# Moving eight modulation groups of the last layer from a feed-forward into an attention stage

## The chip, the cores and the metric

The kernel runs on one core of one Trainium2 chip. The metric is the device time of one execution in microseconds (us), the median of several runs. The engines are named as the profile names them: PE (matrix products), PEld (its weight loads), DVE (vector), ACT (scalar), SP (issues the weight loads from HBM). Times in the trace count from the first instruction.

## The reference, cut to what matters

Two blocks of two layers each run one after the other on 512 tokens of width 1024, in float32. The change touches the second block's modulation vectors. They depend only on two conditioning vectors `c` and `c_ctx`, so they can be computed at any time before they are used:

```
mod   = silu(c)     @ ada_w[i] + ada_b[i]     # 1024 -> 6144, for layer i = 0, 1 of the second block
mod_c = silu(c_ctx) @ ada_w[i] + ada_b[i]
shift_m, scale_m, gate_m, shift_f, scale_f, gate_f = split(mod, 6)
h = rmsnorm(x, norm_mix_w[i]) * (1 + scale_m) + shift_m
x = x + gate_m * mixer(h);   x = x + gate_f * swiglu(modulated norm of x)
```

Order of stages: first block (mixer, memory attention, convolutional feed-forward; then the same again for its second layer), second block layer 0 (`ab_mixer`, which contains the neighbourhood attention; swiglu), layer 1 (`cd_mixer`, swiglu). Layer 1's shift and scale are first needed when layer 0 is almost over.

## The kernel before, in words

**Weights.** SP streams weight chunks from HBM in one written order (`weight_plan`). Ordinary chunks (1 MB) go through two raw buffers; ACT rounds each into `w_hi` and DVE subtracts into `w_lo`, and PE makes three products from them (L355, L356, L357). A stage splits the first chunk of the next stage at its end (`hi_until`, `lo_until`). `stream(end)` issues up to two ordinary chunks past the end of the stage, but an "aside" chunk only if it lies before `end`.

**Modulation.** `ada_w` of a layer is 6144 columns: 12 groups ("fours") of four chunks of 128 columns (512 KB each). The chunks are used raw, without a split, from four side slots. A group is: 32 small products on PE (`mod_blocks`, L3077; 64 records in the trace), a copy of the 128x128 result by ACT (L3133), a transpose on PE (`mod_turn`, L3089), and an addition of the bias by DVE into `modT` (L3159). At the end DVE turns scales into gains with four small operations (L3203). `conv_ffn` spreads the 12 groups of layer 0 over the first convolutional feed-forward and the 12 of layer 1 over the second, between the halves of its 22 column steps (`MOD_AT`). The first four groups of the order `FOURS` hold the gates, the other eight shift and scale.

**Neighbourhood attention.** `ab_mixer` projects u, v, q and k, and calls `attention_pairs` with the name "na": 16 units (4 head pairs x 4 query tiles), then "cx" with 8 smaller units for the context. In unit u PE does, in this order: the products of the main scores of u (banks 0 and 1; it waits until DVE has read those of u-1), the side scores of u (banks 2 and 3, columns 0 to 255), the transposes of u-2 (L2305, three groups of four in two banks), and the mixing of u-3 (L2319, L2322). One semaphore, raised after the side scores, tells DVE and ACT that unit u is ready. DVE then adds the bias table (L2342) and takes the maximum (L2348); ACT copies the side scores (L2412), copies the first transposes of u-2 out of their bank (L2386) and exponentiates u-1 (L2396). After every fourth unit DVE takes out the result of a head pair (L2367), and the mixing of the next pair waits for it. SP issues nothing in this stage, since `stream` is called with end 0. The output projection `out_both` follows ("abo"); its first weight chunk was split before the attention began.

The order of the work on each engine is the order of the code; semaphores alone hold it back.

Of the kernel before, what the change touches and what calls it, by code (L numbers as in the profile page):

```python
# [26 lines left out]
P = 128  # L27
D = 1024
KD = D // P
# [10 lines left out]
RING = 2  # L40
ASIDE = 4
SLOT = 2048
BCOLS = SLOT // KD
# [92 lines left out]
class Kernel:  # L136


    def __init__(self, nc, ctx, ins, out):
# [19 lines left out]
        self.w_hi = sb("w_hi", [P, 2, SLOT], F32R)  # L159
        self.w_lo = sb("w_lo", [P, 2, SLOT], F32R)  # L160
        base = nc.sbuf_base
        self.arena = sb("arena", [P, ARENA])
# [16 lines left out]
        self.ps = ctx.enter_context(nc.psum_tensor("ps", [P, 8, BANK], F32))  # L179
        self.landed = [ctx.enter_context(nc.semaphore(f"weights_landed_{i}")) for i in range(RING + ASIDE)]  # L180
        self.chunks, self.issued = [], 0
        self.slot_of, self.before_in_slot, self.last_in_slot, self.turn = [], [], {}, 0
        self.nth, self.whole, self.turn_aside = [], [], 0
        self.signals, self.latest, self.entry, self.lane = {}, {"main": {}, "lane": {}}, {}, None
# [4 lines left out]
        self.block = ctx.enter_context(nc.Block())  # L189
        self.slot_total = [0] * (RING + ASIDE)  # L190
        self.target = []
# [40 lines left out]

    def add_chunk(self, kt, cols, srcs, aside=False):

        c = len(self.chunks)
        if aside:
# [11 lines left out]
        self.slot_total[s] += 16 * len(srcs)  # L248
        self.target.append(self.slot_total[s])
        self.chunks.append((kt, cols, srcs))  # L250

    def raw_chunk(self, i):
        kt, cols, _ = self.chunks[i]
        s = self.slot_of[i]
        at = 2 * KD * SEQ + (s - RING) * KD * P
        slot = self.raw[:, s, 0:kt * cols] if s < RING else self.scratch_sb[:, at:at + kt * cols]
        return slot.rearrange("p (k n) -> p k n", k=kt)
# [6 lines left out]
    def wait_landed(self, eng, i):  # L264
        eng.wait_ge(self.landed[self.slot_of[i]], self.target[i])

    def stream(self, sp, end):

        while self.issued < min(end + RING, len(self.chunks)):
            i = self.issued  # L270
            before = self.before_in_slot[i]
            if self.slot_of[i] >= RING:
                if i >= end:
                    break
                if before is not None:
                    sp.wait_ge(*self.chunk_used[before])
            elif before is not None:
                sp.wait_ge(self.split_lo, self.nth[before] + 1)
            at = 0
            for src in self.chunks[i][2]:  # L280
                n = src.shape[-1]
                sp.dma_start(self.raw_chunk(i)[:, :, at:at + n], src).then_inc(self.landed[self.slot_of[i]], 16)
                at += n
            self.issued += 1
# [205 lines left out]
def weight_plan(k):  # L490
# [39 lines left out]
    for l in range(2):  # L530
        if l == 0:
            mix(I["ev_w_in"][0], [("hg_qf", 2048, 3072, 0), ("hg_v", 3072, 3584, 1), ("ret_v", 1024, 1536, 1),
                                  ("ret_qk", 0, 1024, 0), ("hg_g", 3584, 4096, 0), ("ret_g", 1536, 2048, 0)])
            begin("ev_out")
            by_quarters(I["ev_w_out"][0], KD, ks=(4, 0))
        else:
            mix(I["od_w_in"][0], [("od_qk", 0, 2048, 0), ("od_v", 2048, 3072, 1)])
            begin("od_out")
            by_quarters(I["od_w_out"][0], KD)
        mix(I["xa_w_q"][l], [(f"xa_q{l}", 0, D, 0)])  # L540
        mix(I["xa_w_kv"][l], [(f"xa_k{l}", 0, D, 0), (f"xa_v{l}", D, 2 * D, 1)])
        begin(f"xa_o{l}")
        by_quarters(I["xa_w_o"][l], KD)
        gate, up = I["ffn_w_in"][l][:, 0:D_FF], I["ffn_w_in"][l][:, D_FF:2 * D_FF]
        modulation = tiles(I["ada_w_2"][l])
        for m in range(KF):
            first[f"ffn_in{l}", m] = len(k.chunks)
            k.add_chunk(KD, 2 * P, [tiles(x)[:, :, m * P:(m + 1) * P] for x in (gate, up)])
            for four in (f for f in range(12) if MOD_AT[f] // 2 == m):
                first[f"ada{l}", four] = len(k.chunks)  # L550
                for x in range(4):
                    at = 4 * FOURS[four] + x
                    k.add_chunk(KD, P, [modulation[:, :, at * P:(at + 1) * P]], aside=True)
# [1702 lines left out]

def attention_pairs(k, name, units, wide, scores, table, v_of, out_of, bufs, end=0):

# [76 lines left out]
    def _(dve):  # L2335
        def largest(u):
# [44 lines left out]
    def _(act):  # L2381
# [639 lines left out]


def conv_ffn(k, W, l):

# [30 lines left out]
    for i in range(48):  # L3055
        k.chunk_used[block_chunk(i)] = s_block(i // 4 + 1)
# [7 lines left out]
    def _(pe):  # L3064
# [26 lines left out]
        def turn_gates():  # L3091
            pe.wait_ge(*s_modT(5))
            for which in range(2):
# [4 lines left out]
        for m in range(KF):  # L3098
            k.wait_split(pe, chunk(m))
            w = k.split_chunk(chunk(m))  # L3100
            for half, sem in ((0, s_gate), (1, s_up)):
# [12 lines left out]
                scales.tensor(pe, 2 * m + half)  # L3114
                for four in range(12):
                    if MOD_AT[four] + 3 == 2 * m + half:
                        mod_turn(four)
                for four in range(12):
                    if MOD_AT[four] == 2 * m + half:
                        mod_blocks(four)  # L3120
# [4 lines left out]
    def _(act):  # L3125
        k.hi_until(act, chunk(0) + 1)
        done = 0
        for m in range(KF + 1):
            while done < 12 and MOD_AT[done] < 2 * m:
                act.wait_ge(*s_block(done + 1))  # L3130
# [21 lines left out]
    def _(dve):  # L3152
# [12 lines left out]
        for m in range(KF + 1):  # L3165
            while done < 12 and MOD_AT[done] + 3 < 2 * m:
                mod_add(done)
# [32 lines left out]
        for base, name in ((8, f"nm{l}"), (32, f"nf{l}")):  # L3200
            for i in range(2):
                x = modT[:, base:base + 8, i]
                dve.scalar_tensor_tensor(x, x, 1.0, k.col(name, 0, 8), ALU.add, ALU.mult).then_inc(*s_modT.up(1))  # L3203

    k.loading(s_stored(32))
    k.bank_free, k.h_ready = {5: s_rows(11), 6: s_rows(12), 7: s_modT(12)}, {}
    for m in range(KF):
# [175 lines left out]
def ab_mixer(k, W):  # L3383
# [634 lines left out]
```

## Time and profile before

| | us |
|---|---|
| runs | 3445.39, 3447.53, 3448.63 |
| median | 3447.53 |
| profiled execution | 3449.23 |
| its span, first to last instruction | 3447.4 |
| PE busy | 3249.3 (94%) |
| DVE busy, ACT busy | 1532.9 (44%), 1146.4 (33%) |
| mean granted PE clock | 0.98 of full speed |

A busy share says how much of the span an engine has records for; PE's records overlap, and their ends are modelled, so starts are the safer reading. What a change is worth is read from the stage that it touches. The second convolutional feed-forward runs from about 1410 to 1690 us, the neighbourhood attention from 2025.9 to 2123, the output projection of `ab_mixer` begins at 2156.7.

### The profile page before, as it was taken

Reading aid. Unit: us, or ns where it says so; the run is one execution under the profiler, and the core shown is the slowest. Engines: PE = TensorE matmul, PEld = TensorE weight load, DVE = VectorE, ACT = ScalarE, POOL = GpSimd, SP = SyncE. Lnnn points to the kernel's source line nnn. Section 1 sums busy time; section 2 is a strip of 40 time slices with the busy share of each in tenths; the row PEclk is TensorE's granted clock in tenths of the full one; section 3 lists DMA queues with packets and bytes.
Section 4 is the critical chain, followed back from the end, with each engine's and each line's share of the span. In section 5 each row is a group of like instructions: output and inputs, shape, how many; then the busy total and the mean of one; then the engine's idle time right before and its main releaser. Section 6 shows DMA issues by size and latency. Waiting matters only on the chain. (4 is left out here: it accounts for less than half of the span.)

```text
span 3447.4 us, 41132 instructions
## 1 busy us (share of the span) xinstructions
PE 3249.3 (94%) x17456; PEld 2654.7 (77%) x17456; DVE 1532.9 (44%) x2127; ACT 1146.4 (33%) x1707; POOL 1.2 (0%) x6
## 2 busy tenths in 40 slices
PE   8886999999999899999998987999999999989998
PEld 6765888888776688888887865788888877578876
DVE  5743645554343564555423355522223544442233
ACT  4314453222325445322224235431112443342222
POOL 0000000000000000000000000000000000000000
PEclk9998999999999999999999999999999999999999
DMA  4211325773241032577422300322222332033332
GB/s 143 64 56 62 111 74 153 186 187 123 73 125 62 25 98 85 142 187 186 127 90 71 93 13 5 118 62 70 65 62 98 122 121 80 5 107 98 98 101 77
DMA packets 418150, 329.55 MB, mean 96 GB/s; under 512 B 23464, under 2 KB 358888, under 8 KB 417712
## 3 DMA queue, kind: packets, MB, share of 16 engines
q1 hardware_dynamic: 401872, 317.66, 31.1%
q10 hardware_dynamic: 16096, 9.26, 1.1%
q8 instruction: 139, 2.28, 0.3%
q14 instruction: 43, 0.35, 0.0%
HBM read 324.74 MB, written 2.15 MB: 95 GB/s over the span
## 5 line engine op out<-in xcount | busy, mean ns | idle before, releaser
L314 DVE TENSOR_TENSOR w_lo<-raw,w_hi 128x1024 fp32r<-128x1024 f32 (+1 forms) x494 | 570.3, 1196 | 802.9 <-ACT w_hi L302 797.1
L302 ACT CAST w_hi<-raw 128x1024 fp32r<-128x1024 f32 (+1 forms) x494 | 484.2, 1030 | 1037.2 <-PE ps L357 779.0
L355 PE MATMUL ps<-slots,w_hi 128*128 128x512 f32 (+1 forms) x1680 | 663.4, 395 | 59.1 <-DVE arena L861 27.4
L357 PE MATMUL ps<-slots,w_lo 128*128 128x512 f32 (+1 forms) x1680 | 643.5, 383 | 0.0
L356 PE MATMUL ps<-slots,w_hi 128*128 128x512 f32 (+1 forms) x1680 | 643.1, 383 | 0.0
L355 PE MATMUL ps<-hT_hi,w_hi 128*128 128x512 f32 (+2 forms) x1360 | 485.8, 357 | 12.6 <-DVE w_lo L314 4.0
L356 PE MATMUL ps<-hT_lo,w_hi 128*128 128x512 f32 (+2 forms) x1360 | 480.3, 353 | 0.0
L357 PE MATMUL ps<-hT_hi,w_lo 128*128 128x512 f32 (+2 forms) x1360 | 479.5, 353 | 0.0
L355 PEld LDWEIGHTS ps<-slots,w_hi 128*128 128x128 f32 x1680 | 317.5, 189 | 135.6 <-issue 54.0
L356 PEld LDWEIGHTS ps<-slots,w_hi 128*128 128x128 f32 x1680 | 317.8, 189 | 65.2 <-issue 7.1
L357 PEld LDWEIGHTS ps<-slots,w_lo 128*128 128x128 f32 x1680 | 317.4, 189 | 62.2
L355 PEld LDWEIGHTS ps<-hT_hi,w_hi 128*128 128x128 f32 (+1 forms) x1360 | 257.6, 189 | 54.6 <-issue 15.0
L355 PE MATMUL ps<-w_hi,hT_hi 128*128 128x512 f32 x712 | 283.8, 399 | 13.5 <-DVE hT_lo L1255 5.9
L356 PEld LDWEIGHTS ps<-hT_lo,w_hi 128*128 128x128 f32 (+1 forms) x1360 | 257.8, 190 | 36.2 <-issue 1.5
L357 PEld LDWEIGHTS ps<-hT_hi,w_lo 128*128 128x128 f32 (+1 forms) x1360 | 257.5, 189 | 35.5
L356 PE MATMUL ps<-w_lo,hT_hi 128*128 128x512 f32 x712 | 278.9, 392 | 0.0
L357 PE MATMUL ps<-w_hi,hT_lo 128*128 128x512 f32 x712 | 278.6, 391 | 0.0
L3884 DVE TENSOR_TENSOR arena<-arena,ps 128x512 f32<-128x512 f32 (+1 forms) x66 | 39.6, 600 | 435.7 <-ACT arena L3867 435.7
L3867 ACT ACTIVATE arena<-ps 128x512 f32<-128x512 f32 (+1 forms) x66 | 34.8, 528 | 472.8 <-PE ps L357 472.8
L355 PEld LDWEIGHTS ps<-w_hi,hT_hi 128*128 128x128 f32 x712 | 134.8, 189 | 45.0 <-issue 16.3
L356 PEld LDWEIGHTS ps<-w_lo,hT_hi 128*128 128x128 f32 x712 | 134.9, 189 | 29.8 <-issue 2.3
L357 PEld LDWEIGHTS ps<-w_hi,hT_lo 128*128 128x128 f32 x712 | 134.7, 189 | 28.2
(386 smaller groups left out, 3503.7 us busy)
## 6 DMA issues: line engine op xcount, KB each, us to landing
scratch_sb<-in_ada_w SPq DMA_DIRECT2D x96, 512.0 KB, 6.4
raw<-in_ffn_w_in SPq DMA_DIRECT2D x88, 512.0 KB, 7.3
raw<-in_ffn_w_down SPq DMA_DIRECT2D x30, 1024.0 KB, 5.0
raw<-in_ffn_w_gate SPq DMA_DIRECT2D x44, 512.0 KB, 4.0
raw<-in_ffn_w_up SPq DMA_DIRECT2D x44, 512.0 KB, 5.3
raw<-in_ffn_w_out SPq DMA_DIRECT2D x20, 1024.0 KB, 5.0
raw<-in_ev_w_in SPq DMA_DIRECT2D x16, 1024.0 KB, 5.3
raw<-in_xa_w_kv SPq DMA_DIRECT2D x16, 1024.0 KB, 5.2
```

What stands on the lines that cost most here:

```text
L302: act.copy(self.split_chunk(c)[0][:, half], self.raw_chunk(c)[:, half]).then_inc(self.split_hi, 1)
L314: ins = dve.tensor_tensor(lo[:, half], self.raw_chunk(c)[:, half], hi[:, half].bitcast(F32), ALU.subtract)
L355: pe.matmul(out, w[0], x[0], start=first, stop=False)
L356: pe.matmul(out, w[0], x[1], start=False, stop=False)
L357: return pe.matmul(out, w[1], x[0], start=False, stop=last)
L3867: act.activation(sil[:, m % 2, span(part)], gate_of(m, part), ACT.Silu).then_inc(*s_silu.up(1))
L3884: dve.tensor_tensor(act_t[:, m, span(part)], sil[:, m % 2, span(part)], up_of(m, part), ALU.mult).then_inc(*s_product.up(1))
```

## The change

Layer 1's groups 4 to 11 leave the second convolutional feed-forward. Their 32 chunks stand in SP's order behind the weights of `ab_mixer`'s input projections and ahead of those of its output projection. They land in eight new slots, `spare_raw`, that lie over `w_hi` and `w_lo`; so SP first joins all engines' earlier work. The object `LateModulation` puts a group into each pair of units of "na": in the even unit the small products stand between main scores and side scores, and ACT's copy behind the copy of the side scores; in the odd unit the transpose stands at the same place on PE, and DVE's addition behind the maximum. Gains of layer 1 are finished by DVE in unit 15. In `conv_ffn` all loops over groups run to `nf` in place of 12. The diff, cut to its core:

```diff
+        self.spare_raw = nc.alloc_sbuf_tensor_at("spare_raw", [P, 4 * SLOT], F32, offset=nc.sbuf_base - 16 * SLOT)
...
-            for four in (f for f in range(12) if MOD_AT[f] // 2 == m):
+            for four in (f for f in range(12 if l == 0 else 4) if MOD_AT[f] // 2 == m):
...
                                     ("ab_v", 2048, 2560, 1)])
+            first["ada_late"] = len(k.chunks)
+            modulation = tiles(I["ada_w_2"][1])
+            for four in range(4, 12):
+                for x in range(4):
+                    at = 4 * FOURS[four] + x
+                    k.add_chunk(KD, P, [modulation[:, :, at * P:(at + 1) * P]], spare=True)
             for name in ("mix_out0", "mix_out0_side"):
...
     @block.sync
     def _(sp):
+        if late:
+            k.join(sp, "pe", "dve", "act", "pool")
         k.stream(sp, end)
...
                 if u:
                     pe.wait_ge(*s_side(u))
+                if late:
+                    late.free(pe, u)
+                    late.tensor(pe, u)
...
             dve.tensor_reduce(sm(0, u), src, AX.X, ALU.max, negate=True).then_inc(*s_negmax.up(1))
+            if late:
+                late.vector(dve, u)
...
                 act.copy(both(L[:, u % 2], ALL)[:, :, SEQ:ALL], xbanks(u)).then_inc(*s_side.up(1))
+                if late:
+                    late.scalar(act, u)
...
+def finish_gains(k, dve, l, s_modT):
+    for base, name in ((8, f"nm{l}"), (32, f"nf{l}")):
+        for i in range(2):
+            x = k.modT[l][:, base:base + 8, i]
+            dve.scalar_tensor_tensor(x, x, 1.0, k.col(name, 0, 8), ALU.add, ALU.mult).then_inc(*s_modT.up(1))
...
+class LateModulation:
+    def __init__(self, k, first, rows):
+        self.k, self.first, self.rows = k, first, rows
+        self.s_block, self.s_rows, self.s_fold, self.s_modT = stage_sems(
+            k, "ada_late", "pe:mod_block", "act:mod_rows", "pe:mod_fold", "dve:modT")
+        for i in range(32):
+            k.chunk_used[first + i] = self.s_block(i // 4 + 1)
+        self.block, self.turned = k.ps[:, 2, SIDE:SIDE + P], k.ps[:, 3, SIDE:SIDE + P]
+    def free(self, pe, u):
+        four = u // 2
+        if u % 2 == 1 and four < 8:
+            pe.wait_ge(*self.s_rows(four + 1))
+        elif 0 < four < 9:
+            pe.wait_ge(*self.s_modT(four))
+    def tensor(self, pe, u):
+        k, four = self.k, u // 2
+        if four >= 8:
+            return
+        if u % 2 == 0:
+            k.wait_landed(pe, self.first + 4 * four + 3)
+            for kk in range(KD):
+                for x in range(4):
+                    ins = pe.matmul(self.block[32 * x:32 * x + 32], k.conditions[:, kk],
+                                    k.raw_chunk(self.first + 4 * four + x)[:, kk], start=kk == 0, stop=kk == KD - 1)
+            ins.then_inc(*self.s_block.up(1))
+        else:
+            pe.transpose(self.turned, self.rows[:, four % 2], k.ident).then_inc(*self.s_fold.up(1))
+    def scalar(self, act, u):
+        four = u // 2
+        if u % 2 == 0 and four < 8:
+            act.wait_ge(*self.s_block(four + 1))
+            if four >= 2:
+                act.wait_ge(*self.s_fold(four - 1))
+            act.copy(self.rows[:, four % 2], self.block).then_inc(*self.s_rows.up(1))
+    def vector(self, dve, u):
+        four = u // 2
+        if u % 2 == 1 and four < 8:
+            at = 4 * FOURS[4 + four]
+            dve.wait_ge(*self.s_fold(four + 1))
+            dve.tensor_tensor(self.k.modT[1][:, at:at + 4], ap(self.turned, 0, [[32, 4], [1, 2]]),
+                              ap(self.k.col("adab1", at, 4), 0, [[1, 4], [0, 2]]), ALU.add).then_inc(*self.s_modT.up(1))
+            if four == 7:
+                dve.wait_ge(*self.s_modT(8))
+                finish_gains(self.k, dve, 1, self.s_modT)
...
     modT = k.modT[l]
+    nf = 12 if l == 0 else 4
     for m in range(KF):
...
-        dve.wait_ge(*s_modT(12))
...
+        dve.wait_ge(*s_modT(nf))
+        if l == 0:
+            finish_gains(k, dve, l, s_modT)
...
     L, Pb, PT, recips = H(2, 2 * ALL), H(3, 2 * ALL), H(2, 2 * TALL, P), H(2, SEQ)
+    late = LateModulation(k, W["ada_late"], H(2, P))
...
-                    lambda h, kt: v[:, kt, h * 64:(h + 1) * 64], lambda p: q[:, p, 0:SEQ], (L, Pb, PT, diag, recips))
+                    lambda h, kt: v[:, kt, h * 64:(h + 1) * 64], lambda p: q[:, p, 0:SEQ], (L, Pb, PT, diag, recips), end=W["mix_out0"], late=late)
```

## Rows read from the trace of the kernel before

**Rows 1.** Busy time by window: the second convolutional feed-forward, then the attention's units.

```profile
core 0: us, PE busy (x) PEld busy (x) DVE busy (x) ACT busy (x) POOL busy (x), PEclk, DMA share, GB/s
1440.00:1700.00 260.00, 260.00 (x1771) 214.06 (x1771) 143.57 (x194) 63.72 (x84) 0.00 (x0) 1.00 0.69 183
2029.00:2123.00 94.00, 79.36 (x760) 56.83 (x760) 67.40 (x83) 58.71 (x117) 0.00 (x0) 0.96 0.01 1
```

**Rows 2.** Timeline of PE in the feed-forward, around one group (start, duration).

```profile
1511.65 0.39 PE L357 MATMUL ps<-slots,w_lo 128*128 128x512 f32 x1
...
1517.10 0.40 PE L357 MATMUL ps<-slots,w_lo 128*128 128x512 f32 x1
...
1517.53 1.96 PE L3077 MATMUL ps<-scratch_sb,conditions 128*32 128x128 f32 x64
1519.41 0.50 PE L355 MATMUL ps<-slots,w_hi 128*128 128x512 f32 x1
...
1519.98 0.39 PE L357 MATMUL ps<-slots,w_lo 128*128 128x512 f32 x1
```

**Rows 3.** Timeline, one unit of the attention on three engines (idle before, releaser).

```profile
2049.30 1.56 PE L3416 MATMUL ps<-arena 64*128 64x512 f32 x8
...
2050.91 0.59 ACT L2412 COPY scratch_sb<-ps 128x512 f32<-128x512 f32 x1 [1.67 <-PE ps L3416]
...
2051.54 0.59 ACT L2386 COPY scratch_sb<-ps 128x512 f32<-128x512 f32 x1
...
2052.17 1.75 DVE L2348 TENSOR_REDUCE stat<-scratch_sb 128x2 f32<-128x1536 f32 x1
...
2052.27 0.63 PE L2305 MATMUL ps<-perms_sb,scratch_sb 128*128 128x128 f32 x4 [0.39 <-ACT scratch_sb L2386]
...
2054.51 1.56 PE L3416 MATMUL ps<-arena 64*128 64x512 f32 x8
```

**Rows 4.** Timeline, SP and PE: the feed-forward's first four modulation chunks and their use.

```profile
1428.22 3.79 SPq L282 DMA_DIRECT2D scratch_sb<-in_ada_w  x4
...
1437.86 1.95 PE L3077 MATMUL ps<-scratch_sb,conditions 128*32 128x128 f32 x64 [1.61 <-issue]
```

**Rows 5.** Timeline, the attention's first units on ACT, PE and DVE.

```profile
2023.64 1.56 ACT L771 COPY arena<-ps 128x512 f32<-128x512 f32 x3 [14.26 <-PE ps L357]
...
2025.85 2.57 PE L3416 MATMUL ps<-arena 64*128 64x512 f32 x8 [2.24 <-ACT arena L771]
...
2028.45 1.22 DVE L2342 TENSOR_TENSOR scratch_sb<-ps,arena 128x1024 f32<-128x1024 f32 x1 [2.92 <-PE ps L3416]
...
2029.73 2.93 PE L3416 MATMUL ps<-arena 64*128 64x512 f32 x8 [1.32 <-DVE scratch_sb L2342]
```

**Rows 6.** Windows, columns as in group 1: after the attention's start, after a long wait.

```profile
2025.80:2033.00 7.20, 5.50 (x16) 2.32 (x16) 3.27 (x3) 0.88 (x2) 0.00 (x0) 0.53 0.00 0
...
2156.60:2162.40 5.80, 5.73 (x14) 4.55 (x15) 5.43 (x4) 2.14 (x2) 0.00 (x0) 0.50 0.95 325
```

**Rows 7.** One line's or tile's instructions: ACT's copy, DVE's addition, the gains (min/median/max).

```profile
L3133 ACT COPY arena<-ps x24: 248/268/269, 570.9 to 1671.6; 128x128 f32<-128x128 f32 x24
...
L3159 DVE TENSOR_TENSOR modT<-ps,cols x12: 158/159/167, 1461.4 to 1688.2; 128x8 f32<-128x8 f32 x12
L3203 DVE SCALAR_TENSOR_TENSOR modT<-modT,cols x4: 160/161/163, 1689.6 to 1689.8; 128x8 f32<-128x8 f32 x4
```

**Rows 8.** Timeline at a change of head pair: DVE's take-out, PE's wait.

```profile
2064.26 0.68 DVE L2367 TENSOR_TENSOR arena<-ps,scratch_sb 128x512 f32<-128x512 f32 x1
...
2065.08 1.53 PE L2319 MATMUL ps<-scratch_sb,arena 128*64 128x128 f32 x24 [1.77 <-DVE arena L2367]
```

**Rows 9.** Timeline at the start of the output projection: DVE and PE.

```profile
2154.13 2.29 DVE L1564 TENSOR_TENSOR hT_lo<-arena,hT_hi 128x2048 fp32r<-128x2048 f32 x1 [2.09 <-ACT hT_hi L1514]
...
2156.34 2.35 DVE L314 TENSOR_TENSOR w_lo<-raw,w_hi 128x1024 fp32r<-128x1024 f32 x2
2156.67 0.77 PE L355 MATMUL ps<-w_hi,hT_hi 128*128 128x512 f32 x1 [5.50 <-DVE hT_lo L1564]
```

More of the change, by code:

```diff
@@ L41 @@
 ASIDE = 4
+SPARE = 8
 SLOT = 2048
@@ L179, in __init__ @@
         self.ps = ctx.enter_context(nc.psum_tensor("ps", [P, 8, BANK], F32))
-        self.landed = [ctx.enter_context(nc.semaphore(f"weights_landed_{i}")) for i in range(RING + ASIDE)]
+        self.landed = [ctx.enter_context(nc.semaphore(f"weights_landed_{i}")) for i in range(RING + ASIDE + SPARE // 4)]
         self.chunks, self.issued = [], 0
         self.slot_of, self.before_in_slot, self.last_in_slot, self.turn = [], [], {}, 0
-        self.nth, self.whole, self.turn_aside = [], [], 0
+        self.nth, self.whole, self.turn_aside, self.turn_spare = [], [], 0, 0
         self.signals, self.latest, self.entry, self.lane = {}, {"main": {}, "lane": {}}, {}, None
@@ L189, in __init__ @@
         self.block = ctx.enter_context(nc.Block())
-        self.slot_total = [0] * (RING + ASIDE)
+        self.slot_total = [0] * (RING + ASIDE + SPARE // 4)
         self.target = []
@@ L228, in col, with add_chunk @@
         return self.cols[:, a:a + n]
-    def add_chunk(self, kt, cols, srcs, aside=False):
+    def add_chunk(self, kt, cols, srcs, aside=False, spare=False):
         c = len(self.chunks)
-        if aside:
+        if spare:
+            s = RING + ASIDE + self.turn_spare
+            self.turn_spare = (self.turn_spare + 1) % SPARE
+            self.nth.append(None)
+        elif aside:
             s = RING + self.turn_aside
@@ L247, in add_chunk, with landing @@
         self.last_in_slot[s] = c
-        self.slot_total[s] += 16 * len(srcs)
-        self.target.append(self.slot_total[s])
+        self.slot_total[self.landing(s)] += 16 * len(srcs)
+        self.target.append(self.slot_total[self.landing(s)])
         self.chunks.append((kt, cols, srcs))
+    def landing(self, s):
+        return s if s < RING + ASIDE else RING + ASIDE + (s - RING - ASIDE) // 4
     def raw_chunk(self, i):
@@ L254, in raw_chunk @@
         s = self.slot_of[i]
-        at = 2 * KD * SEQ + (s - RING) * KD * P
-        slot = self.raw[:, s, 0:kt * cols] if s < RING else self.scratch_sb[:, at:at + kt * cols]
+        aside, spare = (s - RING) * KD * P, (s - RING - ASIDE) * KD * P
+        if s < RING:
+            slot = self.raw[:, s, 0:kt * cols]
+        elif s < RING + ASIDE:
+            slot = self.scratch_sb[:, 2 * KD * SEQ + aside:2 * KD * SEQ + aside + kt * cols]
+        else:
+            slot = self.spare_raw[:, spare:spare + kt * cols]
         return slot.rearrange("p (k n) -> p k n", k=kt)
@@ L264, in wait_landed @@
     def wait_landed(self, eng, i):
-        eng.wait_ge(self.landed[self.slot_of[i]], self.target[i])
+        eng.wait_ge(self.landed[self.landing(self.slot_of[i])], self.target[i])
     def stream(self, sp, end):
@@ L281, in stream @@
                 n = src.shape[-1]
-                sp.dma_start(self.raw_chunk(i)[:, :, at:at + n], src).then_inc(self.landed[self.slot_of[i]], 16)
+                sp.dma_start(self.raw_chunk(i)[:, :, at:at + n], src).then_inc(self.landed[self.landing(self.slot_of[i])], 16)
                 at += n
@@ L2254, in attention_across, with attention_pairs @@
     return [(k.slot(homes[m]), s_lo(m + 1)) for m in range(chunks * heads)]
-def attention_pairs(k, name, units, wide, scores, table, v_of, out_of, bufs, end=0):
+def attention_pairs(k, name, units, wide, scores, table, v_of, out_of, bufs, end=0, late=None):
     L, Pb, PT, diag, recips = bufs
@@ L3020, in conditions @@
     k.conditions_ready = s_cleared(1), s_silu(2)
+def finish_gains(k, dve, l, s_modT):
[28 more added lines that the diff above has]
+            ins.then_inc(*self.s_block.up(1))
+        else:
+            pe.transpose(self.turned, self.rows[:, four % 2], k.ident).then_inc(*self.s_fold.up(1))
[16 more added lines that the diff above has]
+                finish_gains(self.k, dve, 1, self.s_modT)
@@ L3052, in conv_ffn @@
     modT = k.modT[l]
+    nf = 12 if l == 0 else 4
     for m in range(KF):
         k.chunk_used[chunk(m)] = s_up(m + 1)
-    for i in range(48):
+    for i in range(4 * nf):
         k.chunk_used[block_chunk(i)] = s_block(i // 4 + 1)
@@ L3091, in turn_gates @@
         def turn_gates():
-            pe.wait_ge(*s_modT(5))
+            pe.wait_ge(*s_modT(min(5, nf)))
             for which in range(2):
@@ L3114, in _ @@
                 scales.tensor(pe, 2 * m + half)
-                for four in range(12):
+                for four in range(nf):
                     if MOD_AT[four] + 3 == 2 * m + half:
                         mod_turn(four)
-                for four in range(12):
+                for four in range(nf):
                     if MOD_AT[four] == 2 * m + half:
@@ L3128, in _ @@
         for m in range(KF + 1):
-            while done < 12 and MOD_AT[done] < 2 * m:
+            while done < nf and MOD_AT[done] < 2 * m:
                 act.wait_ge(*s_block(done + 1))
@@ L3165, in _ @@
         for m in range(KF + 1):
-            while done < 12 and MOD_AT[done] + 3 < 2 * m:
+            while done < nf and MOD_AT[done] + 3 < 2 * m:
                 mod_add(done)
@@ L3198, in _ @@
                 dve.tensor_tensor(part[1][:, x], act_t[:, x], part[0][:, x].bitcast(F32), ALU.subtract).then_inc(*s_y_lo.up(1))
-        dve.wait_ge(*s_modT(12))
[L3200 to L3203, printed above, removed]
+        dve.wait_ge(*s_modT(nf))
+        if l == 0:
+            finish_gains(k, dve, l, s_modT)
     k.loading(s_stored(32))
-    k.bank_free, k.h_ready = {5: s_rows(11), 6: s_rows(12), 7: s_modT(12)}, {}
+    k.bank_free, k.h_ready = {5: s_rows(nf - 1), 6: s_rows(nf), 7: s_modT(nf) if nf > 5 else s_gates(1)}, {}
     for m in range(KF):
```

## The prediction

> **What bounds the kernel now.** I read the busy time by window first, for the two stages that the change touches. In the feed-forward PE is busy for 260.00 of 260 us at full clock, while DVE, ACT and the DMA engines (share 0.69) have room: whatever leaves PE there shortens the stage by its whole length [rows 1]. In the attention's units PE is busy for 79.36 of 94 us, DVE for 67.40, ACT for 58.71, and nearly nothing is loaded [rows 1]. It looks as if 14.6 us of PE lay open there, so next I read one unit in the timeline. From main scores to main scores a unit takes 5.21 us (2049.30 to 2054.51), and in it PE waits once, 0.39 us, for ACT: scores ready, ACT copies the side scores (0.59), then the first transposes (0.59), and only then may PE go on with the third set of transposes [rows 3]. DVE and ACT wait for PE's scores in every unit (ACT 1.67 us in the one shown). So PE sets the pace in a steady unit as well. The rest of its open time lies where work in an even unit can't go: the first units, the change of head pair, where PE waits 1.77 us for DVE [rows 8], and the end.
>
> **What the feed-forward gives back.** Each of the eight groups costs PE 64 records of products and a transpose. In the rows 24 plain products take 5.45 us (1511.65 to 1517.10), 0.227 each. From 1511.65 to 1519.98 there are 27 such steps, 6.13 us, but 8.33 pass: a group with a transpose costs 2.20 us [rows 2]. Eight give **17.6 us**. The lower bound takes the products alone, 1.88 us from their start to the next product's: 15.0. ACT's copies, DVE's additions and the gains there lie beside busy PE and give nothing; nor do SP's 32 issues, as PE waits for no chunk there after the first group.
>
> **What the attention pays.** The place decides. In an even unit the products stand between main and side scores, and the one semaphore that releases DVE and ACT comes after the side scores; so no work of unit u runs beside them, and everything PE does later in the unit moves back with them.
>
> *The first group.* SP may issue only when ACT's last copy of the projections is done, at 2025.20 [rows 5]; PE starts at 2025.85. In the feed-forward the first four chunks were issued from 1428.22 and PE, which had waited 1.61 us for them, started at 1437.86: 9.64 us [rows 4]. Here that gives 2034.84, while PE is through with the main scores (two thirds of 2.57) at 2027.6: a wait of 7.3 us, for which nothing else stands ready on PE. DVE and ACT have no unit to work on either. The clock: granted 0.53 over the attention's first 7 us, that is mostly its lower level, 1.2 GHz, and 0.50 for 5.8 us after a PE wait of 5.50 us [rows 6, 9]. So I let the first group run at half speed, 2 x 1.88 = 3.76, and the side scores as before, 0.86. Unit 0 is ready at 2039.5 in place of 2028.42, 11.1 us later; at full clock it would be 8.8. The scores of unit 1 took 2.93 us at the lower clock against 1.56 later [rows 3, 5]; they come late enough to gain some of that back, from 0 to 1.4, of which I take 0.7. Sum **+10.4**, ends 7.4 and 11.7 (SP as late as PE, 0.65, no gain).
>
> *Seven more groups.* 1.95 us each, the record's length [rows 4], **+13.6**; ends 1.88 and 2.20 [rows 2], 13.2 and 15.4. Their chunks are in time: a group is issued when the group two before it is through, and needed two groups, some 25 us, later, against 9.64.
>
> *Eight transposes* in odd units, ahead of the side scores: four transposes take 0.63 [rows 3], so 0.16 each, **+1.3**; ends 0 and 2.6 (2.20 less 1.88 each).
>
> *ACT's copy*, 0.27 us [rows 7], stands between the copy of the side scores and that of the first transposes, just on the chain of PE's 0.39. Seven times (in unit 0 nothing follows yet): **+1.9**, ends 0 and 2.1.
>
> *DVE's addition*, 0.16 us [rows 7]. DVE is through with its maximum at 2053.92 and PE asks for the addition before the products of the next unit, a full microsecond past 2054.51: a margin of over 1 us covers it. Not so in unit 2, where DVE's maximum (1.75) and the addition outlast PE's main scores (1.04) by 0.9 us. Part of that comes back, since later waits of that unit on ACT then find it done: **+0.3**, ends 0 and 0.9. Nor at the three changes of head pair, which fall in odd units: take-out, and with it PE's wait of 1.77 [rows 8], stands behind the addition, and in unit 15 behind the gains, four short operations 0.07 us apart [rows 7]: 0.5 + 0.4 + 0.1 for their wait, **+1.0**, ends 0.5 and 1.6.
>
> **What the output projection pays.** The new chunks lie over `w_hi` and `w_lo`, so the projections' last stage no longer splits the first chunk of the output projection. Before, DVE made the low part of the operand (2154.13 to 2156.42), PE started at 2156.67, and DVE went on to the second chunk [rows 9]. Now DVE has the first chunk's 2.35 us in front of that start: **+2.35**; ACT's half of it runs beside DVE's operand. The load itself is hidden: its two chunks stand behind the last new chunks in SP's queue, which wait for the sixth group (unit 10), and have the rest of the attention to land. Nothing else waits behind them: SP's next issues belong to the output projection.
>
> **The sum.** 10.4 + 13.6 + 1.3 + 1.9 + 0.3 + 1.0 + 2.35 = 30.85 us paid, 17.6 gained: **+13.2** on the profiled execution's 3449.23, 3462.5. That execution lies 1.7 above the median of the runs, 3447.53; I give **3461** for the median. All low ends together give +5.9, all high ends (with 15.0 gained) +21.7.
>
> The Trainium skill, DMA: Bandwidth & Descriptors, section Anatomy of one DMA, fits a transfer of another issuing path as 2.0 us plus its bytes at 436 GB/s: an estimate of 6.8 us for the 2 MB of a group. By that the first wait would be 2.8 us shorter and the sum +10.4. The trace does not agree, 9.64 us for just these chunks [rows 4], and the row decides.
>
> **The rivals.**
> *The first group is there in time.* SP has had nothing to do, and if its join were passed early, the 7.3 us of waiting would go: +5.9, 3454. Against it: the join asks for the same last copy as PE's start, and the slots lie over buffers that PE reads up to there.
> *The attention swallows the groups (not slower).* If PE's 14.6 open us took the seven groups with their transposes and copies, 13.2 - 14.6 = -1.4: 3446. It decides at the length of a steady pair of units: 10.4 us if they are swallowed, 12.8 by my sum. For it speaks PE's 84% share; against it the single wait of 0.39 in a unit [rows 3] and the place ahead of the semaphore.
> *Changes of the array's shape.* Main and side scores use 64x128, the products 128x32, the transpose 128x128 [rows 2, 3]: two more changes in each of 16 units, 32. In the feed-forward a transpose and two changes cost at most 0.32 us beyond the products [rows 2]; if each change here cost half of that, 0.16, it would be 5.1 us more: 3466. It shows if a group in the attention takes over 2.2 us from the end of the main scores to the side scores. The Trainium skill, TensorEngine Tiling (Array Packing), section Key Properties, says that changing the tiling mode drains the engine; by that rule this rival holds. The rows' 0.32 bounds what such a drain can be here.
>
> **How the numbers follow.** Forecast 0.76, weights in time 0.08, swallowed 0.06, shape changes 0.10. 0.2% of the median, 6.9 us, is about what a measurement of this kernel can tell from no change: 3440.6 to 3454.4. Slower by more: nearly all of the forecast, the shape changes, and a little of the weights in time, 0.84. Within: most of the latter and of the swallowed groups, and the forecast's low end, 0.13. Faster: 0.03, where swallowed groups meet early weights. The forecast alone reaches from 3455 to 3467; with the first and the third rival the range is 3451 to 3469.
>
> **What would show it.** Right: in unit 0 a PE wait of about 7 us in front of the first products, even units some 2.2 us longer than odd ones, PE's wait for ACT near 0.66 in even units, PE's start in the output projection 2.3 us later after its operand, and a feed-forward 17 to 18 us shorter with PE still without a gap. Wrong: products in the attention that start with no wait, units that stay at 5.2 us, or a feed-forward that shrinks by less because something else then ends last there.

## The result and the profile after

The changed kernel takes 3460.88 us (median of 5 runs, 3457.20 to 3464.58) against 3447.53 (5 runs, 3445.39 to 3448.63): a ratio of 1.0037, 95% interval 1.0026 to 1.0048. The forecast was 3461, slower. Its profiled execution took 3461.18, its span is 3459.4 us, 12.0 longer than before.

Time by stage comes first, taken between starts that both traces have: SP's issue of the feed-forward's first modulation chunks [rows 4], PE's first main score in the attention [rows 5], the first score of the stage behind it (the 8 small units), PE's first product of the output projection [rows 9], the end. "Changed again" is a second profiled execution of the same kernel (experiment 8).

| us | before | changed | changed again | forecast of the difference |
|---|---|---|---|---|
| feed-forward's chunks issued to attention | 597.63 | 579.14 | 580.11 | -17.6 |
| attention | 98.47 | 130.56 | 127.53 | +28.5 |
| small units, to the output projection | 32.35 | 34.19 | 33.43 | +2.35 |
| from there to the end | 1290.73 | 1290.83 | 1291.20 | 0 |

The first issue itself came at 1428.22, 1424.68 and 1428.13; what runs ahead of it is the same in all three. So the second execution, with the same head start as before, is the fairer sum: -17.5, +29.1, +1.1 and +0.5 make 13.1 of the spans' 13.0; the forecast was 13.2.

The windows of the changed kernel that answer to [rows 1] (feed-forward, then 94 us of the attention, from unit 4 on, as units 1 to 3 are disturbed by the first group):

```profile
core 0: us, PE busy (x) PEld busy (x) DVE busy (x) ACT busy (x) POOL busy (x), PEclk, DMA share, GB/s
1440.00:1700.00 260.00, 260.00 (x1347) 215.77 (x1346) 146.77 (x186) 65.08 (x79) 0.00 (x0) 1.00 0.43 119
2036.00:2130.00 94.00, 82.42 (x1036) 59.06 (x1033) 55.17 (x82) 48.52 (x102) 0.00 (x0) 0.96 0.42 115
```

PE is still without a gap in the feed-forward, so it gave its work back in full. In the attention PE is busy for 82.42 of 94 us in place of 79.36, a mere 3 us more, while DVE falls from 67.40 to 55.17 and ACT from 58.71 to 48.52: 94 us held units 1 to 15 there and hold units 4 to 15 here. The products did not fill PE's open time; they pushed the units apart.

The timeline of SP and PE in the changed kernel's first three units answers to [rows 4, 5]:

```profile
2003.70 9.28 SPq L297 DMA_DIRECT2D spare_raw<-in_ada_w  x7
2003.82 1.65 PE L3505 MATMUL ps<-arena 64*128 64x512 f32 x4 [2.24 <-ACT arena L792]
2013.21 3.64 PE L3086 MATMUL ps<-spare_raw,conditions 128*32 128x128 f32 x64 [7.74 <-DMA spare_raw<-in_ada_w]
2016.78 1.23 PE L3505 MATMUL ps<-arena 64*128 64x256 f32 x4
2019.33 1.13 PE L3505 MATMUL ps<-arena 64*128 64x512 f32 x4 [1.32 <-DVE scratch_sb L2368]
...
2022.68 1.13 PE L3505 MATMUL ps<-arena 64*128 64x512 f32 x4 [1.33 <-DVE scratch_sb L2368]
2024.59 3.52 PE L3086 MATMUL ps<-spare_raw,conditions 128*32 128x128 f32 x64 [0.78 <-issue]
```

PE waits 7.74 us for the first group's weights, which are used 9.51 after their issue, and then runs it in 3.57 to the side scores. Unit 2's main scores start 18.86 after the stage's first; before it was 8.14 (2033.99 less the 2025.85 of [rows 5]). The second group runs at the lower clock as well, which the forecast did not have. A steady pair of units:

```profile
2036.40 1.13 PE L3505 MATMUL ps<-arena 64*128 64x512 f32 x4
2037.45 1.69 PEld L3086 LDWEIGHTS ps<-spare_raw,conditions 128*32 128x32 f32 x64 [0.76 <-issue]
2037.45 1.95 PE L3086 MATMUL ps<-spare_raw,conditions 128*32 128x128 f32 x64
2039.34 0.70 PE L3505 MATMUL ps<-arena 64*128 64x256 f32 x4
2039.97 1.09 PE L2331 MATMUL ps<-perms_sb,scratch_sb 128*128 128x128 f32 x8
2040.09 0.59 ACT L2440 COPY scratch_sb<-ps 128x512 f32<-128x512 f32 x1 [3.76 <-PE ps L3505]
2040.57 0.28 ACT L3098 COPY scratch_sb<-ps 128x128 f32<-128x128 f32 x1
2040.73 0.61 ACT L2414 COPY scratch_sb<-ps 128x512 f32<-128x512 f32 x1
2041.48 0.63 PE L2331 MATMUL ps<-perms_sb,scratch_sb 128*128 128x128 f32 x4 [0.41 <-ACT scratch_sb L2414]
...
2043.72 1.13 PE L3505 MATMUL ps<-arena 64*128 64x512 f32 x4
2044.78 0.33 PE L3090 MATMUL ps<-perms_sb,scratch_sb 128*128 128x128 f32 x1
2045.04 0.70 PE L3505 MATMUL ps<-arena 64*128 64x256 f32 x4
2045.67 0.86 PEld L2331 LDWEIGHTS ps<-perms_sb,scratch_sb 128*128 128x128 f32 x8 [0.33 <-issue]
...
2049.38 1.13 PE L3505 MATMUL ps<-arena 64*128 64x512 f32 x4
```

The even unit takes 7.32 us, the odd one 5.66; before, each took 5.21 [rows 3]. PE's wait for ACT is still 0.41. And the output projection, to be set against [rows 9]: DVE now has the first chunk's low part (2 of the 4 shown) between the operand and PE's start.

```profile
2163.86 2.29 DVE L1585 TENSOR_TENSOR hT_lo<-arena,hT_hi 128x2048 fp32r<-128x2048 f32 x1 [2.08 <-ACT hT_hi L1535]
2166.07 4.62 DVE L329 TENSOR_TENSOR w_lo<-raw,w_hi 128x1024 fp32r<-128x1024 f32 x4
2168.57 0.76 PE L370 MATMUL ps<-w_hi,hT_hi 128*128 128x512 f32 x1 [7.66 <-DVE w_lo L329]
...
2171.27 0.53 PE L370 MATMUL ps<-w_hi,hT_hi 128*128 128x512 f32 x1
2171.63 0.39 PE L371 MATMUL ps<-w_lo,hT_hi 128*128 128x512 f32 x1
```

### The profile page after: what moved, and what is told of

Read it like the earlier page. It is cut to its first block and busy times, and to the rows that moved or that the text cites. A ratio compares the mean times of both kernels' runs of the same rounds, so it can differ in the third digit from the quotient of the medians.

```text
span 3459.4 us, 41125 instructions
## 1 busy us (share of the span) xinstructions
PE 3252.4 (94%) x17456; PEld 2656.1 (77%) x17456; DVE 1532.8 (44%) x2127; ACT 1143.1 (33%) x1707; POOL 1.2 (0%) x6
## 5 line engine op out<-in xcount | busy, mean ns | idle before, releaser
L370 PE MATMUL ps<-hT_hi,w_hi 128*128 128x512 f32 (+2 forms) x1360 | 486.0, 357 | 12.6 <-DVE w_lo L329 4.0
L372 PEld LDWEIGHTS ps<-w_hi,hT_lo 128*128 128x128 f32 x712 | 134.2, 189 | 28.1
```

What stands on the lines that cost most here:

```text
L370: pe.matmul(out, w[0], x[0], start=first, stop=False)
L372: return pe.matmul(out, w[1], x[0], start=False, stop=last)
```

## The experiments

Each was timed against runs of the kernel before on the same chip: median 3447.77 (21 runs) for 1 to 4, 3446.92 (18) for 5 to 8, 3445.84 (21) for 9 and 10. Ratios are to those. My theory is the forecast's account, with the corrections that the trace asks for; its main rivals are that the attention's part is not where I put it (the shape of the arrays, ACT, the split), or that the parts hide each other.

| | median us | ratio (95%) | attention us |
|---|---|---|---|
| 1 conv only | 3430.35 | 0.9950 (0.9936 to 0.9963) | 100.04 |
| 2 attention only | 3479.20 | 1.0086 (1.0072 to 1.0100) | 129.91 |
| 3 first group ahead | 3452.85 | 1.0015 (1.0006 to 1.0024) | 118.35 |
| 4 behind the scores | 3453.51 | 1.0017 (1.0008 to 1.0026) | 120.74 |
| 5 split in the attention | 3460.53 | 1.0037 (1.0025 to 1.0049) | 130.00 |
| 6 three moves | 3439.86 | 0.9977 (0.9968 to 0.9987) | 110.65 |
| 7 transposes only | 3460.08 | 1.0035 (1.0022 to 1.0048) | 127.03 |
| 8 changed again | 3458.79 | 1.0034 (1.0022 to 1.0046) | 127.53 |
| 9 two moves | 3443.15 | 0.9989 (0.9978 to 0.9999) | 111.10 |
| 10 three moves again | 3441.42 | 0.9981 (0.9972 to 0.9990) | 113.91 |

The last column is of one execution each, and it scatters. Experiment 1 leaves the attention as it was before the change, and it took 100.04 there against 98.47; two executions of the changed kernel took 130.56 and 127.53, two of the kernel with all three moves 110.65 and 113.91. So 1 to 3 us between two rows of it can be no more than that scatter.

**1. The feed-forward's half alone.**

```diff
-            first["ada_late"] = len(k.chunks)
...
-    late = LateModulation(k, W["ada_late"], H(2, P))
+        dve.memset(k.modT[1][:], 0.0)
```

> Only the half of the change that takes work away: the eight groups leave the feed-forward and are not computed anywhere (layer 1's shift and scale are filled with zeros instead). The forecast's theory: PE alone ends that stage, so 17.6 us come back, 3447.5 - 17.6 = 3430, and the output projection starts as before. Rival (something else ends last in the feed-forward once the groups are gone): clearly less, 3434 or more.

3430.35: 17.4 us gained at the medians; the interval from the chunks' issue to the attention is 580.09, 17.54 less than before. The feed-forward's term stands.

**2. The attention's half alone.**

```diff
-            for four in (f for f in range(12 if l == 0 else 4) if MOD_AT[f] // 2 == m):
+            for four in (f for f in range(12) if MOD_AT[f] // 2 == m):
-    nf = 12 if l == 0 else 4
+    nf = 12
```

> Only the half that adds work: the feed-forward keeps all twelve groups, and the attention computes the eight a second time and writes them again. The forecast's theory: the whole 30.9 us that the attention and the output projection pay, 3447.5 + 30.9 = 3478. If the attention swallowed groups in PE's open time: some 14.6 less, 3464. If changes of the array's shape cost 0.16 each: 5 more, 3483.

3479.20, 31.4 more than before. The halves add: -17.4 + 31.4 = +14.0, where the whole change measured +13.4 and +11.9. So no hidden part shows, as far as intervals of 4 to 5 us to either side of each half let one see.

**3. The first group's weights ahead.** They come as two ordinary 1 MB chunks in the projections' raw buffers; the other 28 chunks stay.

```diff
+            for x in range(2):
+                at = 4 * FOURS[4] + 2 * x
+                k.add_chunk(KD, 2 * P, [modulation[:, :, at * P:(at + 2) * P]], whole=False)
-            for four in range(4, 12):
+            for four in range(5, 12):
```

> Only the first group's weights are loaded sooner: two ordinary 1 MB chunks through the two raw buffers, which the projections' last stage no longer needs; the other seven groups as in the changed kernel. The forecast's theory: the wait of 7.7 us in unit 0 goes and nothing takes its place, 3460.9 - 7.7 = 3453. Rival (the wait only moves to the second group, whose chunks are still issued at the attention's start): unit 2 waits instead and 3 us or less are gained, 3458.

3452.85, 8.0 us under the changed kernel (6.8 to 8.3 if each is taken from the kernel before on its own chip). The timeline of PE in its first units:

```profile
2008.02 1.13 PE L3519 MATMUL ps<-arena 64*128 64x512 f32 x4 [2.24 <-ACT arena L798]
2009.08 1.96 PE L3100 MATMUL ps<-raw,conditions 128*32 128x128 f32 x64
2010.97 0.70 PE L3519 MATMUL ps<-arena 64*128 64x256 f32 x4
...
2016.34 1.13 PE L3519 MATMUL ps<-arena 64*128 64x512 f32 x4 [1.33 <-DVE scratch_sb L2374]
2018.25 1.95 PE L3100 MATMUL ps<-spare_raw,conditions 128*32 128x128 f32 x64 [0.78 <-DVE modT L3119]
```

No wait, and both groups take 1.9 us. Unit 2 starts 8.32 after unit 0, as against 8.14 before: the first group, at full clock, costs next to nothing, since the stage before the change ran these units at the lower clock. Over its first 8 us the granted clock is 1.00 here, that is 2.4 GHz; in the changed kernel it is 0.53, mostly 1.2 GHz. So more than the wait of 7.74 went: behind that wait the first group ran in 3.57, here in 1.89 (2009.08 to 2010.97). This second part does not come in every execution: in experiment 10, with the same loads ahead, the first group took 3.57 again (2009.32 to 2012.89). The wait in front of the second group stays, as it comes from DVE's addition.

**4. Behind the scores.** Products and transposes go behind the second set of transposes, after the semaphore that releases DVE and ACT; ACT's copy goes behind its exponentials.

```diff
                 ins.then_inc(*s_turned.up(1))
+                if g == 1:
+                    aside(u + 2)
...
-                if late:
-                    late.scalar(act, u)
...
+            if late and u < n:
+                late.scalar(act, u)
```

> Same work and same loads, another place: the products and the transpose stand after the first two sets of transposes of a unit, behind the semaphore that releases DVE and ACT, and ACT's copy behind the exponentials. The forecast's theory (PE's own time is what a group costs): only what PE waited there is covered, 0.4 us in some 14 units, and in unit 0 DVE works beside the wait for weights, 1 to 3 us: 5 to 9 us less than the changed kernel, 3452 to 3456. Rival (the place ahead of the semaphore is what costs, and PE's 14.6 open us would take the groups): 15 us less, 3446 or below.

3453.51, 7.4 us under the changed kernel. A steady pair on PE:

```profile
2034.30 1.56 PE L3513 MATMUL ps<-arena 64*128 64x512 f32 x8
2035.79 1.09 PE L2330 MATMUL ps<-perms_sb,scratch_sb 128*128 128x128 f32 x8
2036.81 1.95 PE L3094 MATMUL ps<-spare_raw,conditions 128*32 128x128 f32 x64
2038.69 0.65 PE L2330 MATMUL ps<-perms_sb,scratch_sb 128*128 128x128 f32 x4
...
2040.96 1.56 PE L3513 MATMUL ps<-arena 64*128 64x512 f32 x8
2042.45 1.09 PE L2330 MATMUL ps<-perms_sb,scratch_sb 128*128 128x128 f32 x8
2043.38 0.27 PE L3098 MATMUL ps<-perms_sb,scratch_sb 128*128 128x128 f32 x1
2043.93 0.63 PE L2330 MATMUL ps<-perms_sb,scratch_sb 128*128 128x128 f32 x4 [0.28 <-ACT scratch_sb L2422]
...
2046.17 1.13 PE L3513 MATMUL ps<-arena 64*128 64x512 f32 x4
```

The pair takes 11.87 us: 12.98 in the changed kernel, 10.42 before. The even unit (6.66) costs 1.45 more than before, as the products now cover PE's wait for ACT; the odd one (5.21) costs nothing. The scores stand in one piece again (1.49 to the transposes).

**5. The output projection's split at the attention's end.**

```diff
+            if split and u == n + 2:
+                k.lo_until(dve, split + 1)
```

(and `hi_until` likewise on ACT.)

> One edit to the changed kernel: the high and low parts of the output projection's first chunk are made by ACT and DVE at the very end of the attention, before the last take-out, and no longer at the start of the projection. Theory of the forecast: the 2.16 us by which PE's wait there grew (5.50 to 7.66) are this split, so the wait is 5.5 again and the median 3458.7, or up to 1.4 us higher if the clock stays low longer after the shorter wait (it did before: 14 products at 0.63 us against 7). Rival: the wait is something else that ends at the same time (the load's landing, or DVE's operand): the wait stays 7.7 and the time 3460.9.

The wait is 5.49 us and ends on DVE's operand again, yet the median is 3460.53, not to be told from 3460.88 and 3458.79:

```profile
2165.91 0.76 PE L370 MATMUL ps<-w_hi,hT_hi 128*128 128x512 f32 x1 [5.49 <-DVE hT_lo L1585]
...
2171.59 0.57 PE L371 MATMUL ps<-w_lo,hT_hi 128*128 128x512 f32 x1
2172.00 0.40 PE L372 MATMUL ps<-w_hi,hT_lo 128*128 128x512 f32 x1
```

Here 14 products run at the lower clock, in the changed kernel 7, and 9 in its second execution. The 15th starts 10.57 us after ACT begins its operand (2161.43 to 2172.00), against 11.29 there (2161.93 to 2173.22): of 2.17 us only 0.7 are left, and 1.1 against the second execution (11.71).

**6. The three moves together.** The edits of 3, 4 and 5.

> The changed kernel with three moves together: the first group's weights loaded ahead into two ordinary slots, products and transposes behind the second set of transposes with ACT's copy behind its exponentials, and the split at the end of the attention. If the three mend three separate terms, their gains add: 8.0 (first group ahead), 7.4 (place) and 0.8 to 2.2 (split) off 3460.9 give 3443 to 3445, a little faster than the kernel before. Rival: the first two mend the same time in part (in the first units the products' place matters only while PE waits for their weights), and the sum falls short by the 2 to 4 us of the first three units: 3446 to 3449, as before.

3439.86, lower than both theories, and faster than the kernel before. Its first units on PE: both scores of unit 0 are out before the first group, and DVE and ACT have a unit to work on.

```profile
2004.74 1.97 PE L3531 MATMUL ps<-arena 64*128 64x512 f32 x8 [2.24 <-ACT arena L798]
2007.38 2.80 PE L3112 MATMUL ps<-raw,conditions 128*32 128x128 f32 x64 [0.68 <-ACT scratch_sb L2456]
...
2016.61 1.96 PE L3112 MATMUL ps<-spare_raw,conditions 128*32 128x128 f32 x64
```

**7. The transposes alone.** Only the odd units' transposes move to where experiment 4 has them.

```diff
-                    late.tensor(pe, u)
+                    if u % 2 == 0:
+                        late.tensor(pe, u)
...
+                if g == 1:
+                    aside(u + 2)
```

> One edit to the changed kernel: only the eight transposes move, from between the main and the side scores of odd units to behind the second set of transposes; products and ACT's copy stay where they are. Theory of the trace: a transpose between two sets of 64-row products costs 0.46 us there and nothing in its new place, where it lies in PE's wait for ACT: an odd unit takes 5.21 us again and the median falls by 8 x 0.46 = 3.7 to 3457.2. The forecast's price, 0.16 each, gives 3459.6. Rival: the 0.46 is not the transpose but the copy of ACT or the addition of DVE that go with it, which stay: odd units keep some 5.6 us and the time is 3460.9.

The times speak for the rival: 3460.08 (median of six runs; a seventh, of 7256.9, is left out), beside 3458.79 for the changed kernel on that chip. The trace does not:

```profile
2019.34 2.93 PE L3515 MATMUL ps<-arena 64*128 64x512 f32 x8 [1.33 <-DVE scratch_sb L2378]
...
2023.60 2.08 PE L3515 MATMUL ps<-arena 64*128 64x512 f32 x4 [0.17 <-DVE scratch_sb L2378]
...
2037.07 1.13 PE L3515 MATMUL ps<-arena 64*128 64x512 f32 x4
...
2044.39 1.56 PE L3515 MATMUL ps<-arena 64*128 64x512 f32 x8
2045.88 1.09 PE L2332 MATMUL ps<-perms_sb,scratch_sb 128*128 128x128 f32 x8
2046.81 0.27 PE L3100 MATMUL ps<-perms_sb,scratch_sb 128*128 128x128 f32 x1
...
2049.59 1.13 PE L3515 MATMUL ps<-arena 64*128 64x512 f32 x4
```

The even unit takes 7.32 as in the changed kernel, the odd one 5.20 as before the change, so the 0.46 does go with the transpose's place. Why the attention is still only 0.5 shorter than that of experiment 8 is read by units. From unit 3 on it is 2.97 shorter (2031.69 to 2130.88, against 2033.61 to 2135.77 there). In front of that, 0.87 is lost in unit 1 (unit 2 starts 19.75 us after unit 0, not 18.88) and 1.60 in unit 2. Both are the clock: unit 1 ran at a granted 0.50 here and at 1.00 in experiment 8, its scores take 2.93 us, and then PE's next scores wait for DVE's reading of them, as they do in experiment 8; the second group took 3.46 here and 1.95 there. The transpose of unit 1 does wait 0.69 for ACT in its new place, but in time in which PE would wait for DVE in any case. What is left of the 3.7 at the medians is under what they can tell: their intervals are 4 us to either side.

**8. The changed kernel again.**

> The changed kernel once more, as it is, on the same chip as the three edits: 3460.9 again, between 3457 and 3465, and 1.0037 of the kernel before within 0.001. If it comes out elsewhere, the gains of the edits are taken from this run and not from the earlier one.

3458.79 and 1.0034: as expected. What it adds is the clock. The second group:

```profile
2029.03 1.95 PE L3086 MATMUL ps<-spare_raw,conditions 128*32 128x128 f32 x64 [0.78 <-issue]
```

Full speed, where the first execution needed 3.52 for the same records. The waits ahead of it are nearly the same: 8.24 and 0.78 here, 7.74 and 0.78 there.

**9 and 10. Without the split, and the three again.**

> The changed kernel with two of the three moves, the first group's weights loaded ahead and the place behind the scores; the output projection's first chunk is split where the changed kernel splits it. The three moves together came to 3439.9, some 21 us under the changed kernel, while one by one they gained 8.0, 7.4 and 0.3 at the medians. If the split is worth what its trace shows (wait 7.66 to 5.49, of which the clock keeps all but 0.7), this one lies 0.3 to 2.2 above the three: 3440 to 3442, and the missing 5 us belong to the first two together. Rival: the split was hidden in the changed kernel and counts in full only here: 3444 to 3446, with attention as long as that of the three moves (110.65 from PE's start to the next stage's scores).

> The three moves once more, as they are, because their runs lay between 3432 and 3447: 3440 again, between 3437 and 3443, and faster than the kernel before by 0.1 to 0.3%. If the 3439.9 was luck of those runs, 3443 to 3445, where the sum of the single gains puts it.

3443.15 and 3441.42: the three moves are faster than the kernel before by 0.2%, in two sets of runs on two chips; two of them by 0.1%, just outside the interval. On one chip the split is worth 1.7 us at the medians. That alone does not decide about the rival: 3443.15 lies between the two forecasts, and the intervals of 9 and 10 overlap. The traces speak against it. From ACT's start on the projection's operand to the 15th product 9 takes 11.71 us and 10 takes 10.08 (6: 10.12), a gain of 1.6, not far from the 0.7 and 1.1 that the same edit had in the changed kernel; the rival wanted 4 to 6.

That the moves gain more together than one by one is not shown. The runs stand on different chips. Taken from the kernel before on the same chip, the changed kernel has +13.4 and +11.9, 3 has +5.1 and 4 has +5.7, so they gain 7.5 and 6.9 from the middle, 12.6: together 14.4. 9 gained 15.3; 10 and 6, which have the split's 1.6 as well, 17.0 and 19.7. The 1 to 4 us left over are no more than the intervals allow (3 to 4 us to either side of each). In the attention they add too, within its scatter: 127.53 less 9.2 (experiment 3) less 6.8 (4) makes 111.5, reckoned from the first execution's 130.56 it makes 108.5, and 9 has 111.10, 6 has 110.65, 10 has 113.91. From the output projection on, 6 and 10 took 1289.06 and 1289.23, 5 and 7 to 9 took 1290.5 to 1291.2, but 3, with the same work there, 1293.2. Much of the scatter goes with the clock: of the 34 executions of 6, 9 and 10 ten lie at 3432.2 to 3436.3, with a mean granted clock of 0.981 to 0.983, the others at 3438.4 to 3448.9, with 0.977 to 0.980.

## Why the prediction was right, by its steps

**The feed-forward, 17.6.** Measured 17.4 at the medians and 17.5 between the stages' starts. Products and transposes priced from the steps between unlike rows [rows 2], in a stage whose PE has no gap, were enough.

**The first group, +10.4.** Unit 2 starts 10.7 us later than before. Wait 7.74 (7.3 forecast), chunks used 9.51 after issue (9.64), products 3.57 (3.76), and unit 1's scores give back 0.9 (0.7). That SP's join would let it issue early was a rival; SP issued at 2003.70, 0.12 ahead of PE's start. Experiment 3 is that rival made true: 3452.85, where it had 3454, with part of the gain from the clock.

**Unit 2, 2.5 with its group and ACT's copy.** Unit 3 starts 14.40 us later than before in the first execution and 12.80 in the second, so the unit cost 3.7 and 2.1. The wait for DVE's addition is there (0.78). What differs is the clock, and the forecast had no term for a second group at the lower level. Experiments 2 and 5, whose first units are those of the changed kernel, had unit 1 at the lower level as well: unit 3 starts 28.5 and 28.1 us after unit 0 there, against 27.0 and 25.4. The forecast's own terms give 25.6.

**Steady pairs, +2.38.** Measured +2.56, but as a sum of errors that cancel. The products cost 1.89 (1.95). ACT's copy was to cost 0.27 in each even unit and costs 0.02: the copy behind it starts 0.76 after PE's transposes of that unit (2039.97 to 2040.73), in the odd unit without it 0.75, and before 0.75 as well (2050.79 to the 2051.54 of [rows 3]). The step that failed is "just on the chain": ACT's next copy waited for PE's transposes and not for ACT's order, and the record of 0.28 held ACT up for 0.16 at most (2040.57 to 2040.73), which was open. The transposes were to cost 0.16 and the odd unit grew by 0.45. Of this 0.26 is the transpose, and 0.20 is that the scores stand in two pieces: 1.06 to the transpose and 0.63 after it, 1.69, against 1.49 in one piece before. The even unit has the same 0.20: 1.05 + 0.63, and 7.32 - 5.21 = 1.89 + 0.20 + 0.02.

So the rival of the array's shapes was partly right: 0.20 in each of 16 units is 3.2 us at most, where it had 5.1. Its sign, a group over 2.2 us, did not show, since the cost lies in the scores around the group. In the rows PEld loads the first weights of the next shape only as its first product starts (2037.45 for both, after 0.76 idle), while in the output projection, where the shape stays, the load for the second product starts at 2168.71 and the product at 2169.13. The Trainium skill, TensorEngine Tiling (Array Packing), section Key Properties, says that a change of the tiling mode drains the engine; the trace agrees, with some 0.10 us as the price of a change here. That it is the shape, and not any cut in a run of like products, is read from the rows of experiment 4: eight transposes take 1.02 us up to products of another shape (2035.79 to 2036.81), and 0.93 up to another transpose (2042.45 to 2043.38).

**Changes of head pair, +1.0.** PE's waits there are 1.84, 1.84 and 2.27, against 1.77 [rows 8]: 0.64. The last one, on PE's timeline:

```profile
2120.55 2.83 PE L2345 MATMUL ps<-scratch_sb,arena 128*64 128x128 f32 x24 [2.27 <-DVE arena L2395]
```

The addition and the gains delay the take-out by their spacing, not by their length: the addition by 0.07; in unit 15 the gains come 0.19 behind it (2119.22 to 2119.41) and the take-out 0.32 behind them (2119.73), at 0.08 each.

**The output projection, +2.35.** The wait grew by 2.16, from DVE's second piece of work as said. Net of the clock it is 0.7 us between the first execution and experiment 5, where PE came back to 2.4 GHz after 7 products and after 14, and 1.6 between 9 and 10, where it came back after 9 and after 12.

**The sum.** The low clock's extra (0 to 1.6 in unit 2, 1.3 for a slow mixing that comes and goes, and that the kernel before had once too) and the cuts made the attention 29.1 to 32.1 where 28.5 was forecast; the split gave about a microsecond back. "The attention swallows the groups" fails on its own number: a pair of 12.98, nearer to my 12.8 than to 10.4. Experiment 4 shows how far it could have held in another place: 11.87.

That the total came within 0.2 us of the forecast is in part luck. At the steady pair's rates, as an estimate, ACT's seven copies cost 1.7 less than their term and the head pairs 0.4 less, and the output projection cost 0.7 to 1.7 less; against that, the scores in two pieces and the transposes cost some 4 more (0.20 in each even unit, 0.30 over the price in each odd one). The terms that carry the forecast, the feed-forward, the first group's wait and the products, came out as worked. Of the named signs two did not come: even units are 1.66 longer than odd ones, not some 2.2 (2.06 by its own terms), and PE's wait for ACT in them is 0.41, not near 0.66. Both hung on the price of ACT's copy, the first on that of the transposes too.

## What to carry to other kernels

Open time of an engine is not room: ask where in a unit's order the work goes, ahead of or behind the semaphore that releases the other engines. Here the same products cost 2.11 us ahead of it and 1.45 behind it. And a moved step brings its loads along: in a stage that issues nothing else, the first one starts from nothing, and cost 8 us (experiment 3). With its weights loaded ahead and the work behind the release, the change turns from 0.35% slower to 0.1% faster, and with the split at the attention's end to 0.2%.

## What the runs showed of the hardware

After a wait the clock is not the same in two executions of one kernel. The second group's 64 records took 3.52, 3.24, 3.46 and 1.95 us in the changed kernel and experiments 5, 7 and 8, at a granted clock of 0.52 in the first and 1.00 in the last. The window of the second group in the changed kernel:

```profile
2024.60:2028.00 3.40, 3.40 (x64) 3.05 (x64) 0.59 (x2) 0.64 (x2) 0.00 (x0) 0.52 0.70 170
```

and in experiment 8:

```profile
2029.05:2030.90 1.85, 1.85 (x64) 1.66 (x64) 0.59 (x2) 0.64 (x2) 0.00 (x0) 1.00 1.17 285
```

So a term of this kind belongs into the range, not into the sum. The Trainium skill, TensorE: Matmul & The Clock Gate, Part 1, says as much of a kernel's first matmuls: how many of them run at the lower clock differs between runs of one kernel. These rows agree, and for waits inside a kernel: 3.52 against 1.95 us. And a shorter wait need not shorten the time by as much: of the 2.17 us that experiment 5 took off PE's wait, 1.4 came back as seven more products at 1.2 GHz. Nor does the length of the wait settle their number: in the output projection 7, 9, 10, 7, 7, 14 and 9 products ran at the lower clock after 7.66 us (the changed kernel twice, experiments 2, 3, 4, 7 and 9), and 14, 8, 14, 12 and 12 after 5.5 us (the kernel before, experiments 1, 5, 6 and 10).
